# Other shares of the instruction order for feed-forwards that load float32 weights and for three beside a mixer block, in a two-layer hybrid decoder on 8 cores

**Trace summary.** How to read it: one execution, slowest core, us unless ns; L and a number is a source line. 1 busy time by engine, 2 the same in 40 slices (tenths; PEclk the granted TensorE clock), 3 DMA queues, 4 the chain that set the end, 5 groups by cost and what they waited for, 6 DMA issues and landing times.

```text
span 3566.1 us, 85050 instructions; the slowest of 8 cores (3538.4 to 3566.1 us)
## 1 busy us (share of the span) xinstructions
PE 2999.9 (84%) x30256; PEld 1592.7 (45%) x30256; DVE 1814.4 (51%) x3277; ACT 1978.5 (55%) x3989; POOL 675.0 (19%) x1017
## 2 busy tenths in 40 slices
PE   6976798688899967988998898899778899989966
PEld 3533454344445423544454454454344445445433
DVE  3314554554566446456546554654554565565422
ACT  4515654564566546466656655755565675575532
POOL 1132022301301130222022203011201310211132
PEclk9988899889999988999999999999899989999988
DMA  7987567778654686865458648446878745654464
GB/s 154 213 204 211 149 181 196 201 180 208 225 162 146 187 210 180 206 217 183 133 176 226 188 147 254 158 154 193 204 180 212 249 144 169 208 178 137 147 201 136
DMA packets 247355, 660.09 MB, mean 185 GB/s; under 512 B 31008, under 2 KB 62240, under 8 KB 246944
## 3 DMA queue, kind: packets, MB, share of 16 engines
q1 hardware_dynamic: 183584, 467.38, 41.0%
q0 software_dynamic: 63360, 187.28, 24.8%
HBM read 604.28 MB, written 136.12 MB: 208 GB/s over the span
## 4 chain that ended last, share of the span: by engine, by line
PE 52%; DMA 15%; ACT 13%; issue 10%; DVE 7%; POOL 2%; ACTq 0%; DVEq 0%; SPq 0%; POOLq 0%
PE bank L556 12%; PE bank L579 11%; PE bank L563 10%; PE bank L589 8%; DMA f_wi<-win_s 3%; PE bank L788 3%; DMA h_s<-hp_t 2%; DMA f_wi<-ffn_win 2%; DMA f_wo<-ffn_wout 2%; ACT f_sgb L806 1%; PE bank L524 1%; ACT f_sgb L804 1%; DMA wout_s<-f_wo 1%; POOL hp_t L1434 1%; DMA f_wo<-wout_s 1%
## 5 line engine op out<-in xcount | busy, mean ns | idle before, releaser
L556 PE MATMUL bank<-f_xn,f_wi 128*128 128x416 bf16 x3344 | 737.5, 356 | 169.7 <-DMA f_wi<-ffn_win 76.1
L579 PE MATMUL bank<-f_hidb,f_wo 128*128 128x416 bf16 x3344 | 681.3, 353 | 53.8 <-DMA f_wo<-ffn_wout 28.1
L563 PE MATMUL bank<-f_xn,f_wi 128*128 128x416 bf16 x3344 | 713.0, 347 | 5.3 <-DVE f_hidb L1128 3.4
L556 PEld LDWEIGHTS bank<-f_xn,f_wi 128*128 128x128 bf16 x3344 | 315.4, 101 | 449.6 <-issue 241.6
L1122 DVE TENSOR_TENSOR f_sgb<-f_sgb,bank 128x416 f32<-128x416 f32 x440 | 255.8, 581 | 425.6 <-ACT f_sgb L808 424.8
L579 PEld LDWEIGHTS bank<-f_hidb,f_wo 128*128 128x128 bf16 x3344 | 321.2, 101 | 326.6 <-issue 106.8
L563 PEld LDWEIGHTS bank<-f_xn,f_wi 128*128 128x128 bf16 x3344 | 314.9, 100 | 263.4 <-issue 42.8
L589 PE MATMUL bank<-m_u,m_w 128*128 128x417 bf16 (+3 forms) x1840 | 380.7, 351 | 22.1 <-DVE m_u L1101 21.6
L804 ACT ACTIVATE f_sgb<-bank 128x416 f32<-128x416 f32 x440 | 225.2, 512 | 282.1 <-PE bank L556 267.7
L1434 POOL TENSOR_TENSOR hp_t<-hp_t,f_ob 128x416 f32<-128x416 f32 x160 | 174.9, 1093 | 664.6 <-DVE f_ob L1115 646.4
L1128 DVE TENSOR_TENSOR f_hidb<-f_sgb,bank 128x416 bf16<-128x416 f32 x418 | 243.7, 583 | 56.6 <-DVE f_sgb L1122 36.3
(11 more groups left out here) (211 smaller groups left out, 4202.3 us busy)
## 6 DMA issues: line engine op xcount, KB each, us to landing
f_wi<-win_s SPq DMA_DIRECT2D x330, 512.0 KB, 4.5
f_wo<-wout_s SPq DMA_DIRECT2D x256, 352.0 KB, 3.9
m_w<-mix_s SPq DMA_DIRECT2D x248, 256.0 KB, 4.1
f_wi<-ffn_win POOLq DMA_DIRECT2D x88, 512.0 KB, 8.6
win_s<-f_wi SPq DMA_DIRECT2D x88, 512.0 KB, 7.1
h_s<-hp_t POOLq DMA_DIRECT2D x160, 208.0 KB, 4.7
hb<-h_s SPq DMA_DIRECT2D x20, 1664.0 KB, 10.1
hp_t<-h_s POOLq DMA_DIRECT2D x160, 208.0 KB, 5.3
```

The lines of the kernel that those rows point to most:

```text
L556: ins = e.matmul(bk[:, 0:NB], lhsT=f_wi[:, n % 3, c, 0:128], rhs=xn[:, c, :], start=(c == 0), stop=(c == KC - 1))
L563: ins = e.matmul(bk[:, 0:NB], lhsT=f_wi[:, n % 3, c, 128:256], rhs=xn[:, c, :], start=(c == 0), stop=(c == KC - 1))
L579: ins = e.matmul(bk[:, 0:NB], lhsT=f_wo[:, n % 4, c, :], rhs=hid(k, half * 11 + c), start=(half + c == 0), stop=(half * 11 + c == JT - 1))
```

**Starting point.**

| | before |
|---|---|
| median of 3 runs | 3570.09 us (3568.37 to 3827.12) |
| time of the profiled execution | 3567.68 us |
| its span, slowest core (4) | 3566.1 us |
| spans of the 8 cores | 3538.4 to 3566.1 us |
| granted TensorE clock, by core | 0.934 to 0.939 |
| busy: PE / VectorE / ScalarE / GpSimd | 84% / 51% / 55% / 19% |
| bytes moved by DMA | 660.09 MB, mean 185 GB/s |

**Computes.**

```python
def swiglu(x, w_in, w_out):
    gate, up = jnp.split(x @ w_in, 2, axis=-1)      # w_in 1024 x 5632
    return (jax.nn.silu(gate) * up) @ w_out         # w_out 2816 x 1024

for l in range(DEPTH):
    g = norm_g[l]
    h = h + 0.5 * rms_norm(swiglu(rms_norm(h, g[0]), ffn1_w_in[l], ffn1_w_out[l]), g[1])
    m = hybrid_mixer(rms_norm(h, g[2]), mix_w_in[l], mix_w_out[l], ...)
    h = h + rms_norm(m, g[3])
    h = h + 0.5 * rms_norm(swiglu(rms_norm(h, g[4]), ffn2_w_in[l], ffn2_w_out[l]), g[5])
return h[:, N_META:]
```

**Patch.** WIDE holds the share of the order that each of the feed-forwards k = 2 to 18 gets. Those with rounding (4, 7, 14) go from 1.25 to 1.45. Three others (2, 10, 11) go from 1 to 1.15. The other eleven stay at 1, but the shares are divided by their sum, which goes from 17.75 to 18.8. So a share of 1 goes from 177.2 to 167.3 units, one with rounding from 221.5 to 242.6, and k = 2, 10 and 11 get 192.4. The steps of the streams ahead of a feed-forward and behind it (pre norm, loads, post norm) go with it, as their numbers are worked out from its start and end. The numbers of the mixer blocks, of feed-forwards 0, 1 and 19, all instructions and all waits stay.

```diff
--- before.py
+++ after.py
@@ -51,7 +51,8 @@
 TLC = TPAIR + 4 * PS + 1
 
 
-WIDE = [1.25 if FF[k][2] == 0 else 1.0 for k in range(2, NF - 1)]
+
+WIDE = [1.45 if FF[k][2] == 0 else 1.15 if k in (2, 10, 11) else 1.0 for k in range(2, NF - 1)]
 
 
 def f_start(k):
```

**Estimate beforehand.** TensorE was taken to bound the kernel over most of the span. From 3570 us, 15 us of filled waits came off and 3 us of losses were added: 3558 us, 8 times in 10 between 3532 and 3584.

**After the run.** The edit cost 0.55% of the run time.

| | before | after |
|---|---|---|
| median of 5 runs each, same chip | 3568.37 us | 3589.86 us |
| ratio of the runs, 95% interval | | 1.0055 [1.0035, 1.0074] |
| span of the profiled execution, mean of the 8 cores ("the mean core" below) | 3553.7 us | 3573.6 us |

The change makes the kernel 0.55% slower, 20 us.

What follows compares the result with a forecast made beforehand.

Steps and rivals of the forecast that it cites:

- how much work moves: Feed-forwards 4, 7 and 14: 21.1 more units each, 5 us of mixer work on TensorE into each, 15 us in all.
- this work fills waits that lie there anyway: Feed-forwards 4, 7 and 14: moved mixer work fills TensorE's 72.2 us of waits for float32 input tiles, saving 15 us.
- the shares of 1 "shorten by what they lose": Stretches with a share of 1: 5.6% less mixer work; bounded by TensorE, they shorten by as much.
- the three wider shares were given nothing: Feed-forwards 2, 10 and 11: their wider shares act on less starved stretches, so no gain or loss was counted.
- the term for a lower clock and new collisions: No place given: a lower clock or new collisions of the norm steps take back some of the gain, 3 us.
- way to the other side: Several places: pre or post norm steps get input late, TensorE blocks some 6 us at each; with lost overlap, 3590 us.

Runs made afterwards that it cites:

- two halves of the change: Against the kernel before: new boundaries only up to the start of 9, ratio 0.9973; new boundaries only from the start of 10 on, ratio 1.0039.

**Why the prediction was wrong: the work moved as reckoned, but no idle time went away with it.**

The prediction was 15 us saved less 3 us of small losses, 3558 us in a range of 3532 to 3584 us. The kernel took 3589.86 us, 0.55% slower than before [1.0035, 1.0074]. Figures in us below are means of the 8 cores, from one profiled execution of each kernel, where nothing else is said. A feed-forward's stretch runs from its first input matmul to that of the next; a unit is a step of 1 on the scale of numbers by which the streams are merged into the queues.

**Main cause.** TensorE's waits on DMA fell by 19.3 us and its other idle time rose by 39.9 us: 20.8 on the mixer's own steps, 17.2 on the gated feed-forward tiles (f_sgb, f_hidb), 4.2 for which the profile shows no wait, less 2.3 on the norms. The sum, +20.7 us, is the loss. It lies where feed-forwards 10 to 13 now begin against mixer blocks 5 and 6: in their stretches the waits went from 77.8 to 95.2 us, and in those ahead and behind they changed by 1.6 and 0.1. With only those four boundaries moved, the kernel was 0.73% slower [0.42, 1.03]; with only the starts of 10 and 11 moved, 0.52% slower [0.31, 0.72]; with only the boundaries up to 9 moved, 0.27% faster [0.03, 0.51].

**Right: how much work moves.** The prediction put 5 us of TensorE work into each of the three feed-forwards with float32 tiles (4, 7, 14), 15 us in all. TensorE's busy time in their stretches rose by 17.0 us.

**Wrong: that this work fills waits that lie there anyway.** This was the step that failed, and the 15 us were its price. If the work had gone into waits, these three stretches would have kept their length. They took 20.2 us more (706.4 to 726.6), so their idle time didn't fall by 15 us but rose by 3.2. The waits on float32 input tiles did fall in them, by 8.2 us (65.7 to 57.5); other idle time took their place. With only the boundaries up to 9 moved, where the kernel was faster, it was the same: the three had 2.7 us more idle time, and the 7.7 us less were in stretches with a share of 1. Over the whole kernel the waits on DMA fell by 19.3 us, which looks like the 15 us but is luck as far as the prediction goes: only 8.1 us of it are on the float32 input tiles that it named (67.8 to 59.7), and the rest is on bf16 and output tiles.

**Wrong: the shares of 1 "shorten by what they lose".** Taken together they nearly did. The eleven stretches lost 35.8 us of TensorE work and shortened by 28.9, so they gained 6.9 us of idle time, which the prediction had at nothing. One by one the rule fails, as a unit of order is not a fixed amount of work: feed-forward 12 lost 10 units and took 12.0 us more, about half of it for 401 more matmuls (5.6 us of busy time) and half idle; 15 lost 10 units and took 9.4 us more, with 356 more matmuls. Moving a boundary changes which steps of the mixer's chain stand among which matmuls. In this chain a matmul waits for ScalarE or VectorE and these for the matmul, and feed-forward matmuls between two steps can hide that latency.

**Wrong: the three wider shares were given nothing.** The stretches of 2, 10 and 11 gained 9.5 us of idle time. That of feed-forward 10 alone took 20.0 us more, and its waits rose by 10.0 us. The 1.15 for 2, 10 and 11 alone made the kernel 0.58% slower [0.31, 0.86]. The width as such isn't the cause, though: with 10 and 11 put back to 1 beside the 1.45 of 4, 7 and 14, the kernel was 1.30% slower [1.05, 1.56], by two runs of it, and the stretch of 10, narrower than before, still took 19.1 us more. In all kernels in which that stretch lengthened, feed-forward 11 starts 10 to 25 units later against mixer block 5 than before (1728 to 1743 for 1718).

**Wrong: the term for a lower clock and new collisions, 3 us.** The idle time that took the place of the DMA waits was 39.9 us. The prediction's way to the other side named late norm steps and 3590 us. The time came out so by luck, as waits on the norms fell by 2.3 us.

**What the clock did.** Between mixer blocks 5 and 7 TensorE's granted clock fell from 0.965 to 0.949 and its idle time rose from 64.8 to 77.6 us, with nearly the same busy time (539.1 and 540.7 us) for a little less feed-forward work. Over the whole span the clock was the same (0.9365 and 0.9371), and so was the busy time (3000.6 and 2999.2 us). So the loss in these executions is idle time and not slower matmuls.

**Not the load alone.** With most of the sigmoid's and the gate's columns left out, the new order cost 0.57% (0.9844 against 0.9788 of the time before), about as much as at full load. So the loss doesn't need ScalarE and VectorE to be as busy as they are. Whether their load adds to it is open: with these columns left out, the new order cost 7.8 us in waits and 8.7 us in busy time, and at full load 20.7 us in waits. The order of the queues and the latency of the chain are what is left as the cause, by elimination. The Trainium skill, PSUM — Partial Sum Buffer, section Engine vs sequencer instructions, says that the queues of ScalarE, VectorE and GpSimd are strictly first in, first out, and that matmuls start and finish in program order. The trace agrees in so far as TensorE stands still 35 times on core 4 for a gated tile (67.5 us, before 23 times and 47.7 us); that matmuls behind it were ready at the time was not shown.

**Open.** Which pair of instructions makes each of the new waits was not settled. They are many and short: with only the four boundaries moved, three kinds rose by 2.5 to 3.7 us each in feed-forward 12's stretch on core 4. No kernel moved the start of 11 alone. The two halves of the change add up to +0.12% by the timed runs, less than the whole's 0.55%, with each half known to within 0.24%. That boundaries 12 and 13 cost anything beyond 10 and 11 isn't clear either, 0.73% against 0.52% with overlapping intervals.

**What to carry to other kernels.**

Where several chains of dependent steps are merged into in-order queues, an edit of the merge has two terms: the wait that it fills, and the waits of the other chain that it uncovers. Here 17 us of work moved into the three starved stretches, waits on DMA fell by 19.3 us and other idle time rose by 39.9. So check that a stretch that gets more work keeps its length; a fall of the wait that was aimed at doesn't show it. A busy share of 90% doesn't make a stretch deaf to order: the rest can consist of short waits that depend on which step stands beside which. Count the instructions in a stretch, as its units in the order don't tell its work. Change such boundaries one at a time, and time the halves: here one half of the change was worth 0.27% and the other cost more than that.

**What the runs showed that I had not expected.**

A move of two numbers in the merge (1541 to 1548 and 1718 to 1741 units), with the same instructions and the same waits on semaphores, cost 0.52% [0.31, 0.72]. The stretch of a feed-forward could lengthen by 12.0 us while its share of the order shrank by 10 units, as the narrower stretch held 401 matmuls more, and by 19.1 us while it got 7 units narrower.

The granted clock went with the mix of instructions in a stretch: in feed-forward 12's on core 4 it was 0.98 before and 0.91 after, with 401 more matmuls, nearly all small, and 31.7 us of idle TensorE time (198.90 - 167.23) in place of 25.5 (182.90 - 157.40).

The light kernels left out about 0.9 of the columns of three steps for each of 440 tiles and gained only 2.1%, though such a step took 230 ns in place of 550 on ScalarE and 182 in place of 581 on VectorE. VectorE and ScalarE are 51% and 55% busy, and their load bounds little of the span.
